# One 2 MB transfer per expert weight matrix in place of two of 1 MB, in a two-layer encoder with a mixture of experts

## The diff under test

The two halves of a matrix are loaded by one transfer, which waits until both halves are free, and have one semaphore. ScalarE's copy of either half waits for that semaphore.

```diff
+        def raw_matrix(layer, odd, kind):
+
+            at = chunk_base(layer) + ODD_PLACE[kind] if odd else 6 - chunk_base(layer) + 2 * kind
+            return ring[:, at:at + 2, :].rearrange("p a n -> p (a n)")
+
...
-        unit_loaded = [[[sem(f"unit_loaded_{odd}{kind}{b}") for b in range(2)] for kind in range(3)] for odd in range(2)]
+        unit_loaded = [[sem(f"unit_loaded_{odd}{kind}") for kind in range(3)] for odd in range(2)]
...
                 def load_units(e, odd, kind, ring_free=True):
 
                     src = expert((w_gate, w_up, w_down)[kind][layer], e)
-                    k = src.shape[1] // 2
-                    for b in range(2):
-                        if ring_free:
-                            sp.wait_ge(unit_used, nth(kind, e - 2) + (UNITS * layer + b + 1))
-                        sp.dma_start(raw_unit(layer, odd, kind, b).rearrange("p (k n) -> p k n", k=k),
-                                     src[:, b * k:(b + 1) * k, :]).then_inc(unit_loaded[odd][kind][b], 16)
+                    if ring_free:
+                        sp.wait_ge(unit_used, nth(kind, e - 2) + (UNITS * layer + 2))
+                    sp.dma_start(raw_matrix(layer, odd, kind).rearrange("p (k n) -> p k n", k=src.shape[1]), src
+                                 ).then_inc(unit_loaded[odd][kind], 16)
...
                     for b in halves:
-                        act.wait_ge(unit_loaded[odd][kind][b], (e - odd) * 8 + 16 * (NE // 2 * layer + 1))
+                        act.wait_ge(unit_loaded[odd][kind], (e - odd) * 8 + 16 * (NE // 2 * layer + 1))
```

## The program it belongs to

```python
def hierarchical_moe(h, wr_g, br_g, wr_e, br_e, w_gate, w_up, w_down):
    g_prob = jax.nn.softmax((xt @ wr_g + br_g).astype(f32), axis=-1)
    g_p, g_idx = lax.top_k(g_prob, 1)
    ...
    e_l, e_idx = lax.top_k(e_in, TOP_K_INNER)              # 2 of 4 experts of one group
    gate = jax.nn.softmax(e_l, axis=-1) * g_p
    ...
    def expert_block(args):
        xb, e = args
        hid = jax.nn.silu(xb @ w_gate[e]) * (xb @ w_up[e])  # 1024 x 512 each
        return hid @ w_down[e]                              # 512 x 1024
    ...
    y = jnp.zeros_like(xt).at[slot_tok].add(ys * slot_w[:, None].astype(ys.dtype))
```

## Baseline

| | before |
|---|---|
| time, median of 3 | 1385.47 us |
| profiled execution: its own time, its span | 1383.69 us, 1381.7 us |
| TensorE busy over the span | 1207.0 us (87%) |
| VectorE, ScalarE busy | 883.5 us (64%), 741.1 us (54%) |
| experts of layer 0, 440 to 690 us: TensorE, VectorE, ScalarE busy | 232.67, 208.41, 183.37 us of 250 |
| same stretch: granted clock, DMA share, DMA rate | 0.97, 0.99, 368 GB/s |
| 440 to 650 us: mean DMA rate | 382 GB/s |
| transfers of expert weights | 64 of gate, 64 of up, 64 of down, 1 MB each |
| their median time from issue to landing | 10.5, 12.3, 12.5 us |

### Its profile

One profiled execution on the slowest core, in us unless ns is written; L12 is line 12 of the kernel. 1 busy time (PEld: TensorE's weight loads), 2 busy tenths in 40 slices (PEclk: granted clock), 3 DMA queues, 4 the chain that ended last, 5 costly groups with the idle time before them and its releaser, 6 DMA issues.

```text
span 1381.7 us, 16631 instructions
## 1 busy us (share of the span) xinstructions
PE 1207.0 (87%) x5660; PEld 955.8 (69%) x5660; DVE 883.5 (64%) x1131; ACT 741.1 (54%) x932; POOL 230.1 (17%) x227
## 2 busy tenths in 40 slices
PE   3999899979599999999489997777695999999992
PEld 2878755548577888888368884455584788888881
DVE  4233156662569888888452315888445799888883
ACT  4333135551548887777333414555434678788770
POOL 4103433300111000000310061222011111111102
PEclk9999969999789999999789999999795999999996
DMA  8523212323469999999813230002432899999965
GB/s 243 194 91 120 88 45 63 114 101 143 142 243 355 395 389 392 382 385 340 295 59 122 80 130 14 28 27 75 183 114 83 314 371 393 392 393 389 384 237 213
DMA packets 131426, 294.29 MB, mean 213 GB/s; under 512 B 14393, under 2 KB 20553, under 8 KB 131377
## 3 DMA queue, kind: packets, MB, share of 16 engines
q1 hardware_dynamic: 113264, 253.04, 50.8%
q10 hardware_dynamic: 11072, 23.26, 4.4%
q0 software_dynamic: 7040, 17.34, 3.7%
HBM read 278.37 MB, written 23.62 MB: 219 GB/s over the span
## 4 chain that ended last, share of the span: by engine, by line
PE 78%; DVE 10%; issue 5%; DMA 3%; ACT 2%; POOL 1%; SPq 0%; DVEq 0%; POOLq 0%; ACTq 0%
PE psum L1852 25%; PE psum L1561 25%; PE psum L1877 12%; PE psum L1644 3%; PE psum L1676 2%; PE psum L1837 2%; DVE h L1257 2%; PE psum L1742 1%; PE psum L1587 1%; PE psum L1580 1%; DVE h L1249 1%; PE psum L1726 1%; PE psum L1656 1%; PE psum L1860 1%; PE psum L1541 1%
## 5 line engine op out<-in xcount | busy, mean ns | idle before, releaser
L1561 PE MATMUL psum<-work_rounded,h_rounded 128*128 128x512 f32 x512 | 203.1, 397 | 12.7 <-DVE ring_rounded L1116 12.7
L1561 PE MATMUL psum<-work_rounded,hT_rounded 128*128 128x512 f32 x512 | 203.2, 397 | 4.9 <-DVE ring_rounded L1116 4.9
L1852 PE MATMUL psum<-ring_rounded,work_rounded 128*128 128x512 f32 x512 | 201.3, 393 | 0.0
L1116 DVE TENSOR_TENSOR ring_rounded<-ring,work_rounded 128x2048 fp32r<-128x2048 f32 x32 | 73.1, 2291 | 141.0 <-ACT work_rounded L790 141.0
L1877 PE MATMUL psum<-down_hi_rounded,work_rounded 128*128 128x512 f32 x480 | 156.3, 396 | 0.0
L1332 DVE TENSOR_TENSOR ring_rounded<-ring,down_hi_rounded 128x2048 fp32r<-128x2048 f32 x60 | 134.8, 2288 | 31.2 <-ACT down_hi_rounded L994 31.2
L1561 PE MATMUL psum<-ring_rounded,hT_rounded 128*128 128x512 f32 x384 | 151.0, 393 | 0.0
L1332 DVE TENSOR_TENSOR ring_rounded<-ring,h_rounded 128x2048 fp32r<-128x2048 f32 x64 | 143.6, 2285 | 0.7 <-ACT h_rounded L994 0.7
L1332 DVE TENSOR_TENSOR ring_rounded<-ring,hT_rounded 128x2048 fp32r<-128x2048 f32 x64 | 143.7, 2283 | 0.0
L790 ACT ACTIVATE work_rounded<-ring 128x2048 fp32r<-128x2048 f32 x32 | 61.0, 1912 | 126.1 <-PE psum L1561 122.5
L1561 PEld LDWEIGHTS psum<-work_rounded,h_rounded 128*128 128x128 f32 x512 | 98.3, 192 | 34.3 <-issue 13.5
(11 more groups left out here) (185 smaller groups left out, 2040.6 us busy)
## 6 DMA issues: line engine op xcount, KB each, us to landing
ring<-in_moe_w_gate SPq DMA_DIRECT2D x64, 1024.0 KB, 10.5
ring<-in_moe_w_up SPq DMA_DIRECT2D x64, 1024.0 KB, 12.3
ring<-in_moe_w_down SPq DMA_DIRECT2D x64, 1024.0 KB, 12.5
y_rows<-work ACTq DMA_DIRECT2D x32, 512.0 KB, 6.8
ring<-in_na_w_qkv SPq DMA_DIRECT2D x12, 1024.0 KB, 10.4
ring<-in_diff_w_qkv SPq DMA_DIRECT2D x12, 1024.0 KB, 8.1
ring<-in_na_w_o SPq DMA_DIRECT2D x4, 1024.0 KB, 6.2
h_rows<-h ACTq DMA_DIRECT2D x8, 512.0 KB, 4.6
```

The costliest lines, as they stand in the source:

```text
L1116: dve.tensor_tensor(rounded(half_chunk(layer, s, b)), half_chunk(layer, s, b), read_rounded(w_hi[:, b]), ALU.subtract).then_inc(w_split, 1)
L1561: ins = pe.matmul(bank(b0 + t), rounded(l), rounded(r[:, k, :]), start=b == 0 and k == 0 and n == 0, stop=b == 1 and k == 3 and n == 2)
L1852: ins = pe.matmul(bank(to), rounded(l[:, k, :]), rounded(r), start=k == 0 and n == 0, stop=k == KD - 1 and n == 2)
```

## Measured

New time over old: 1.0042, so close to no change.

With one 2 MB transfer per matrix the kernel takes 1388.89 us, the median of 20 runs (1382.02 to 1392.64). The kernel before took 1383.26 us in 20 runs beside it (1378.48 to 1387.10); its first three runs had a median of 1385.47. The ratio is 1.0042, with a 95% interval of 1.0029 to 1.0054: slower by 5.6 us between the medians.

A forecast was written before the change was run, and what follows sets the result against it. The prediction took TensorE to bound the kernel where the change acts, with the added delays absorbed by slack. From 1385.47 us, 0 us, perhaps 0.5 us a layer, led to 1386.2 us, range 1383.8 to 1391.5.

The forecast's parts named there:

- the likeliest case: Whole kernel: a time within 0.2% of the kernel before, given a chance of 0.64.
- TensorE bounds the expert loop: Expert loop: gate-and-up matmuls of successive experts start 17.73 us apart, with no weight transfer between them.
- halving the number of issues and semaphores brings nothing: Weight loads: removing half of the issues and semaphores saves TensorE nothing, as they cost it nothing.
- the first issue comes about 3 us later: SyncE's queue: the first half waits for the second to be free, some 3.4 us; 3.1 us for the last expert.
- the copy waits for all 2 MB: ScalarE's first-half copy waits for the whole matrix; 16.7 us from issue to need, 0.9 us more than the 15.8 to land.
- the queue loses a 1 MB slot early in the layer: Weight queue, early in a layer: possible loss of one 1 MB slot, about 2.7 us, estimated from 382 GB/s.
- The lateness: Last copies of a layer: some 1 to 2.5 us late if the queue loses the slot.
- the overlap: Gate copy to its first matmul: 12.4 us, needing one copy and one subtraction (1.9 and 2.3 us), should absorb the lateness.
- 0 us, perhaps 0.5 us a layer: Sum of the change's effects on the path, giving a time of 1386 us.
- The rival named beforehand: Last four experts of both layers each lose 1 us as lateness grows: 8 us, 1394 us; no separate chance given.
- The slower case: Whole kernel: slower by over 0.2% than the kernel before, given a chance of 0.30.

## Afterwards

### Why the range held and the likeliest case missed

The kernel got slower by 0.42% (1388.89 us against 1383.26), and the main cause that the runs show is lateness of the weights at the end of each layer: each 2 MB load is issued about 3 us later and is usable only when all of it has landed. With both delays put in and the two 1 MB transfers kept, the kernel took 1.0032 times the time of before (1.0016 to 1.0048), and its expert stages took 603.6 us, where the merged kernel's took 603.1 and the kernel before's 600.1. With the issue alone held back it took 1.0019 times (1.0004 to 1.0033); with the longer wait of the copy alone, 0.9997 times (0.9983 to 1.0011).

Point by point:

- That TensorE bounds the expert loop, and that halving the number of issues and semaphores brings nothing, was right. A regular expert takes TensorE 17.69 us with one transfer and, in layer 1, with two. The queue moved 389 GB/s before and 390 GB/s after between 440 and 500 us, and 387 and 393 between 500 and 600, where the kernel with both delays and 1 MB transfers moved 391. The Trainium skill, in the page "DMA: Bandwidth & Descriptors", section "Bandwidth", lists for transfers issued from GpSimd a higher rate the larger a transfer is (341 GB/s at 1 MB, 425 at 16 MB). No such gain shows here, where the loads come from SyncE, several are under way at a time, and the DMA engines' busy share was 0.99 before the change already.
- That the first issue comes about 3 us later and the copy waits for all 2 MB was right. That the queue loses a 1 MB slot early in the layer was held for possible, and it happened. The first load that waits for a free place is issued 5.5 us after the layer's first matmuls before the change (389.76 against 384.26 us) and 8.4 us after them now (396.18 against 387.75). From 376 to 400 us the queue carried 155 GB/s before and 47 after, though the experts' stage itself begins 3.5 us later in the second trace.
- The lateness was forecast at 1 to 2.5 us and measured at 1.7 to 3.5 us for the last three gate matrices of layer 0, and 1.1 us for one in layer 1. The forecast took 15.8 us from issue to landing and 2.7 us for a lost place; a 2 MB gate transfer late in layer 0 took 21.1 us.
- The step that failed is the overlap, and with it the sum, "0 us, perhaps 0.5 us a layer". The forecast counted 12.4 us between a gate copy and that matrix's own matmuls as slack, and looked at the gate matrix only. Three things were missing. The first is that VectorE splits this copy before it makes the hidden rows of the expert under way (the product of gate and up that the down matmuls read), and these had only 2.9 us to spare. Late gate copies used that up, and TensorE lost 0.7 us in layer 0 (0.2 and 0.5 us). The second is the last down matrix. It is issued only when TensorE has used both halves of the one before it, and VectorE splits its first half ahead of making the last expert's hidden rows. That is 0.2 us in layer 0 and 0.7 us in layer 1: in layer 1, from the start of expert 14's gate-and-up matmuls to that of the last 36 down matmuls the chain has 32.47 us (1318.96 to 1351.43) where it had 31.77 us (1315.15 to 1346.92). The third is the last result write of layer 0, which took 5.07 us to land instead of 3.44. The load of the last down matrix was issued 2.0 us later against the start of this write, with the loads of the next layer's first weights behind it. While the write was under way the queues moved 1.30 MB, of which the write is 0.5, against 0.63 MB before. All three full-traffic kernels that hold the issue back show it (5.07, 5.16, 6.01 us), and none of the three others (3.36, 3.44, 3.46). In layer 1, with no next layer, the write takes 2.6 us in both.
- These parts, 1.6 us in the loops and 1.6 us in the write, and 0.3 us in the first experts, less the 0.5 us by which layer 0 before had the longer period, are the 3.0 us that the two traces differ by in the expert stages.
- The rival named beforehand, lateness that grows from expert to expert once the slack is gone, had the right direction. Its 8 us were too much: TensorE lost time near the end of each layer only, 1.6 us over both, and the landing of a write, which the rival did not have, cost as much again.
- The forecast gave 0.64 to "within 0.2%" and 0.30 to slower. The slower case came. The forecast of 1386.2 us started from 1385.47 us; with 20 runs the kernel before has 1383.26, and the added time was 5.6 us instead of 0.7. So part of the nearness of 1386.2 to 1388.89 is luck. Moved to the measured base, the upper end of the range of 1383.8 to 1391.5 would be 1389.3, just above the 1388.89 measured.

What stays open: the stages of the experts explain 3.0 us in the traces, and the medians are 5.6 us apart. Where the rest lies is not shown. One stage that differs is the first layer's attention, from its first staged heads to the output projection: 140.0 us before, 143.1 in the merged kernel, but also 142.6 in the kernel with the late copy alone, whose time is that of before. The first gather starts at 379.5 us in the merged kernel and at 379.8 in the merged kernel with light traffic, and at 375.4 to 378.1 in the six traces with two transfers in the expert loop, one of which merged the first loads alone (377.5). With one trace each, this may be chance or a cost of the change, and no run tells. With the gathers and result writes cut to a quarter, so that the queue was no longer full late in a layer, one transfer took 1.0014 (0.9995 to 1.0034) and two took 0.9989 (0.9974 to 1.0005) of the time of before. The waits for gate matrices were gone, TensorE lost nothing in the loop (244.10 us against 244.09 in layer 0, 244.59 against 244.58 in layer 1), and the excess in the expert stages fell from 3.0 to 1.3 us, yet the medians stayed 3.8 us apart, with overlapping intervals. A small price of the 2 MB transfer itself is neither shown nor excluded: the merged kernel took 1.0042 times the time of before, and two equally late transfers 1.0032.

### What to carry to other kernels

Where a ring of buffers is refilled just in time by a queue that is nearly full, the size of a transfer is also the size of the hold: a load can't be issued before its whole place is free, and with one semaphore nothing of it can be used before all has landed. Here merging gained nothing, as issuing was not on the path and the engines of the queue were already busy nearly all the time. To find the slack of a load, follow all that waits behind it in each engine's program and not only the product that reads it: here the gate copy had 12.4 us to its own product, but the hidden rows behind it had 2.9. Check the last loads of a stage apart from the steady ones, as they fall together with the next stage's prefetch. The Trainium skill has the direction in "DMA: Bandwidth & Descriptors", section "Rules for kernel authors": issue early, wait late. The runs agree as to the issue: held back by some 2.5 us, with nothing else changed, it cost 0.19% (0.04 to 0.33).

### What the runs showed of the hardware

- A queue asked for slightly more than it gives falls behind slowly. With 7.3 MB asked for in each 17.73 us (414 GB/s, from the sizes of the transfers) and about 390 GB/s moved, the landing time of a gate half rose from 10.4 to 15.8 us over a layer. With 6.55 MB asked for it stayed near 6 us (5.9 early, 6.2 late).
- Runs of the same kernel differ with the mean granted clock of TensorE. Over the 58 runs of the kernel before that stood beside the experiments (1378.9 to 1390.3 us), a straight-line fit gives 0.87 us less for each 0.001 of mean clock. The means were 0.930 in these and 0.928 in the 20 runs of the merged kernel. Fitted to a clock of 0.930, the two kernels are 1383.9 and 1386.8 us, 2.9 us apart, close to the 3.0 us of the expert stages. Whether the lower clock follows from the waits or only goes with them, no run here tells.
- TensorE's time for one regular expert, with no wait in it, has one of two values, which holds for a whole layer: 17.73 us in layer 0 and 17.69 in layer 1 of the kernel before, 17.69 and 17.73 in the kernel with the late copy. The granted clock of these stretches is 1.00 in both, the upper level of 2.4 GHz. What chooses between them is open; over a layer they make 0.5 us.
- A 0.5 MB write to memory takes longer beside loads still under way: 3.4 us with 0.63 MB moved in its time, 5.1 us with 1.30 MB, and 6.0 us with 1.62 MB.
